# Pool mixer with tokens on partitions and banded fp32 matmuls, and a last stage that scales rows after transposing

### What does this kernel compute?

```python
POOL_WINDOWS = (2, 4, 8, 16)        # one per group of 256 features

def pool_mixer(u, w_groups, scale):
    # u (B,S,D); w_groups (G,Dg,Dg); scale (D,). Causal trailing-window mean minus token.
    uf = u.astype(jnp.float32)
    c = jnp.cumsum(uf, axis=1)
    count = jnp.arange(1, S + 1, dtype=jnp.float32)[None, :, None]
    outs = []
    for g, w in enumerate(POOL_WINDOWS):
        sl = slice(g * POOL_GROUP, (g + 1) * POOL_GROUP)
        cg = c[..., sl]
        lag = jnp.pad(cg, ((0, 0), (w, 0), (0, 0)))[:, :S]
        outs.append((cg - lag) / jnp.minimum(count, float(w)) - uf[..., sl])
    y = jnp.stack(outs, axis=2)
    z = jnp.einsum('bsgc,gcd->bsgd', y, w_groups).reshape(B, S, D)
    return z * scale

# in second_block, layer 0
h = h + 0.5 * swiglu(rmsnorm_2(h, ffn_pre_norm[0]), ...)       # ffn(1)
h = h + pool_mixer(rmsnorm_2(h, mix_norm[0]), pool_w[0], pool_scale[0])
h = h + 0.5 * swiglu(rmsnorm_2(h, ffn_post_norm[0]), ...)      # ffn(2)
# the last line, after ffn(4)
return rmsnorm_2(h, final_norm)
```

### Which lines change?

The pool products are formed with tokens on partitions: the split activations are the stationary operand, the weights the moving one, and one PSUM bank holds 128 tokens x 512 features. With tokens on partitions the norm's factor is one number per partition, so `mix0`'s sum of squares is four one-column matmuls, and ScalarE and VectorE scale four banks each into `mixed_u`. Window mean and subtraction become a banded matrix: GpSimd builds sums of shifted identities (`spans`) and VectorE the four bands, with a block of their own for the first 16 tokens. For each of the 8 feature tiles TensorE multiplies `mixed_u` (fp32) by the band in five matmuls, of 16, 128, 144, 144 and 128 columns, and VectorE scales and adds the result to xT in one operation. The shifted adds of both engines go, the groups come in the order 0 to 3, and the low split of the fourth feed-forward unit that follows moves from GpSimd to VectorE. In the last stage the transposes of xT are issued between the last down projections, multiplied by the gain as they leave PSUM, and only scaled by the row factor (four numbers per partition) at the end, two chunks each on VectorE and ScalarE. The small constant tiles move behind the big ones in SBUF, and the gaps between the other tiles change, so that nearly every tile gets another address.

```diff
@@ -70,8 +70,8 @@
 UNIT0 = [0, 8, 18, 28]
 CHUNK_OF = [0, 0, 1, 1, 1, 2, 2, 2, 3, 3, 3]
 HT = T // 2
-PAIR_ORDER = {1: [0, 1, 2, 3], 2: [0, 1, 3, 2], 3: [0, 1, 2, 3], 4: [0, 1, 2, 3]}
-PAIR_SLOT = {1: [0, 2, 3, 1], 2: [0, 1, 3, 2], 3: [0, 1, 2, 3], 4: [0, 1, 2, 3]}
+PAIR_ORDER = {1: [0, 1, 2, 3], 2: [0, 1, 2, 3], 3: [0, 1, 2, 3], 4: [0, 1, 2, 3]}
...
@@ -138,6 +137,15 @@
             return ctx.enter_context(nc.semaphore(name))
 
 
+        xT = sb("xT", [P, DT * T])
+        raw = sb("raw", [P, 2 * UNIT])
+        whi = sb("whi", [P, 2 * UNIT], F32R)
+        wlo = sb("wlo", [P, 2 * UNIT], F32R)
+        R = sb("R", [P, T])
+        acc = sb("acc", [P, T])
+        sq = sb("sq", [P, 2 * T])
+        work = sb("work", [P, 6 * T])
+        Tt, At, Ut = (work[:, 2 * j * T:2 * (j + 1) * T] for j in range(3))
...
         flex = ExitStack()
+        sb("flex_gap", [P, 56], F32, flex)
         xghi = sb("xghi", [P, DT * T], F32R, flex)
...
         flex.close()
         f2 = ExitStack()
+        fin = ExitStack()
+        ob = sb("ob", [P, TC * D], F32, fin)
+        g_row = sb("g_row", [P, D], F32, fin)
+        fin.close()
         Xhi, Xlo = [None] * 4, [None] * 4
-        x_gaps = [32, 0, 32, 0]
         for j in range(2):
-            if x_gaps[j]:
-                sb(f"x_gap{j}", [P, x_gaps[j] // 4], F32, f2)
             Xhi[j] = sb(f"Xhi{j}", [P, 7 * HT], F32R, f2)
             Xlo[j] = sb(f"Xlo{j}", [P, 7 * HT], F32R, f2)
         sxhi, sxlo = [None] * 2, [None] * 2
-        sb("sx_gap", [P, 8], F32, f2)
+        sb("sx_gap", [P, 56], F32, f2)
         sxhi[0] = sb("sxhi0", [P, 3 * 512], F32R, f2)
         sxlo[0] = sb("sxlo0", [P, 3 * 512], F32R, f2)
...
         sums = [sb(f"sums{s}", [P, 3 * 512], F32, f2) for s in range(2)]
         kept0 = sb("kept0", [P, 4 * HT], F32, f2)
-        high = ExitStack()
-        xglo_kv = sb("xglo_kv", [P, DT * T], F32R, high)
-        high.close()
-        pl = ExitStack()
-        PW = 16 + T
-        PU = sb("PU", [P, DT * PW], F32, pl)
-        PW2 = sb("PW2", [P, 4 * 2 * 2 * PW], F32, pl)
-        inv = sb("inv", [P, 4 * 16], F32, pl)
-        edges = sb("edges", [P, 4 * 2 * 16], F32, pl)
-        pl.close()
-        fin = ExitStack()
-        Z = sb("Z", [P, DT * T], F32, fin)
-        ob = sb("ob", [P, TC * D], F32, fin)
-        fin.close()
         ot = ExitStack()
         oThi = sb("oThi", [P, NH * T], F32R, ot)
         oTlo = sb("oTlo", [P, NH * T], F32R, ot)
         ot.close()
-        for j in range(2, 4):
...
         sxlo[1] = sb("sxlo1", [P, 3 * 512], F32R, f2)
+        high = ExitStack()
+        xglo_kv = sb("xglo_kv", [P, DT * T], F32R, high)
+        high.close()
+        pl = ExitStack()
+        mixed_u = sb("mixed_u", [P, TC * D], F32, pl)
+        bands = sb("bands", [P, 4 * SPAN], F32, pl)
+        spans = sb("spans", [P, 5 * SPAN], F32, pl)
+        inv = sb("inv", [P, 4 * 16], F32, pl)
+        pl.close()
+        sb("x_gap", [P, 72], F32, f2)
+        for j in range(2, 4):
+            Xhi[j] = sb(f"Xhi{j}", [P, 7 * HT], F32R, f2)
+            Xlo[j] = sb(f"Xlo{j}", [P, 7 * HT], F32R, f2)
         f2.close()
         y1 = ExitStack()
-        y1_gap = sb("y1_gap", [P, 2 * 7 * HT + 8], F32, y1)
+        y1_gap = sb("y1_gap", [P, 2 * 7 * HT], F32, y1)
...
@@ -273,6 +266,8 @@
         bank_x, bank_y, bank_d = ([banks[b] for b in pair] for pair in ((0, 3), (1, 5), (2, 6)))
         plain_banks = [[banks[0:2], banks[2:4]], [banks[5:7], [banks[7], banks[4]]]]
         first_down, later_down = (0, 1, 2, 3, 4, 5, 6, 7), (0, 1, 2, 7, 4, 3, 5, 6)
+        U_BANKS = (0, 1, 2, 7), (3, 5, 6, 0)
+        Z_BANKS = 4, 7, 5, 6
         wide = kept0[:, :]
         t_sums = [sums[0][:, p * 768:(p + 1) * 768] for p in range(2)]
...
@@ -530,10 +520,10 @@
             ffn(1)
             for u in range(2):
                 load(UB["pool"] + u, u, [(slot(raw, u, 4)[:, 2 * j:2 * j + 2, :],
-                                          A["pool_w_2"][0, POOL_ORDER[2 * u + j]].rearrange(
+                                          A["pool_w_2"][0, 2 * u + j].rearrange(
                                               "(t p) c -> p t c", p=P)) for j in range(2)])
 
-            sp.wait_ge(down_done, group_no(2, 0, 0))
+            sp.wait_ge(m7_done, strassen_no(1, FT // 2 - 1, 1) + 1)
             sp.dma_start(inv[:, :], A["inv_count"].to_broadcast([P, 4 * 16])).then_inc(inv_loaded, 16)
             ffn(2)
             dkv = kp(A["w_dkv_2"])
@@ -574,8 +564,11 @@
             column_blocks("w_o", kp(A["w_o_2"][0]), [8, 8])
             ffn(4)
 
+            sp.wait_ge(m7_done, strassen_no(4, FT // 2 - 1, 1) + 1)
+            sp.dma_start(g_row[:, :], A["final_norm_2"].rearrange("(o d) -> o d", o=1).to_broadcast([P, D])
+                         ).then_inc(g_row_loaded, 16)
             for c in range(TC):
-                sp.wait_ge(evacuated, GB["x_out"] + 2 * (c + 1))
+                sp.wait_ge((scaled_vec, scaled_act)[c % 2], c // 2 + 1)
                 sp.dma_start(out[0, c * P:(c + 1) * P, :], ob[:, c * D:(c + 1) * D]).then_inc(stored, 16)
...
             sum_squares("post_ffn", last_splits("down0", len(DOWN)))
             sum_squares("pre0")
             ffn_sums(1)
+            pool.wait_ge(m7_done, strassen_no(1, FT // 2 - 1, 1) + 1)
+            nc.gpsimd.memset(spans[:, :], 0.0).then_inc(span_added, 1)
+            pool.wait_ge(span_added, 1)
+            at_ident = span(0)[:, 16:16 + P]
+            nc.gpsimd.tensor_tensor(at_ident, at_ident, ident[:, :], ALU.add).then_inc(span_added, 1)
+            for w in range(4):
+                pool.wait_ge(span_added, 2 + w)
+                nc.gpsimd.tensor_tensor(span(w + 1)[:, 16:SPAN], span(w)[:, 16:SPAN],
+                                        span(w)[:, 16 - (1 << w):SPAN - (1 << w)], ALU.add).then_inc(span_added, 1)
             sum_squares("mix0")
-            pool.wait_ge(down_done, group_no(2, 0, 0))
-            nc.gpsimd.memset(zeros_before(PU), 0.0).then_inc(pads_ready, 1)
-            nc.gpsimd.memset(zeros_before(PW2), 0.0).then_inc(pads_ready, 1)
-            pool.wait_ge(pads_ready, 2)
-            done = 0
-            for w, taken in ((3, 4), (2, 8)):
-                if w == 2:
-                    split_lo(UB["pool"] + 3, 1)
-                pool.wait_ge(evacuated, GB["pool"] + taken)
-                for step in range(w + 1):
-                    if done:
-                        pool.wait_ge(far_step, done)
-                    window_step(nc.gpsimd, w, step).then_inc(far_step, 1)
-                    done += 1
             sum_squares("post0")
...
@@ -1081,14 +1070,22 @@
                     plain_act(1, pos, (d,))
                     square("pre0", 2 * pos + d, xT)
             ffn(1, "pre0", plain_tail("pool", "mix0", "mix_norm_2"), groups_done, GB["down0"] + 8)
-            root("mix0")
+            root("mix0", rcol[:, :], stat[:, 0:TC])
+            a.wait_ge(rstd_ready, NORM["mix0"] + 1)
             for u in range(2):
-                split_hi(UB["pool"] + u + 2, u, groups_done, GB["pool"] + 4 * (u + 1))
+                for c in (0, 2):
+                    a.wait_ge(u_done, 4 * u + c + 1)
+                    nc.scalar.activation(mixed_u[:, c * D + u * T:c * D + (u + 1) * T], banks[U_BANKS[u][c]][:, :],
+                                         ACT.Copy, scale=rcol[:, c:c + 1]).then_inc(u_act, 1)
+                split_hi(UB["pool"] + u + 2, u, u_done, 4 * (u + 1))
             for pos in range(4):
-                a.wait_ge(mixed_ready, DT if pos > 1 else 2 * pos + 2)
-                plain_act(2, pos)
-                square("post0", 2 * pos, xT, MIXED_ORDER[2 * pos])
-                square("post0", 2 * pos + 1, xT, MIXED_ORDER[2 * pos + 1])
+                for d in range(2):
+                    a.wait_ge(mixed_ready, DT if pos > 1 else 2 * pos + d + 1)
+                    plain_act(2, pos, (d,))
+                    if pos < 2:
+                        square("post0", 2 * pos + d, xT)
+            for k in range(4, DT):
+                square("post0", k, xT)
             ffn(2, "post0", plain_tail("kv", "kv_pre1", "kv_in_norm_2", dst=xghi_kv), down_done, group_no(1, 3, 8))
             split_hi(UB["kv"] + 2, 0, groups_done, GB["kv"] + 2)
...
             ffn(4, "post1", last_tail, groups_done, GB["w_o"] + 8)
-            root("final")
+            root_of(rcol[:, :], banks[2][:, 0:TC], D, final_sums, 1)
+            a.wait_ge(small_root, smalls[0])
+            a.wait_ge(rows_taken, DT)
+            for c in (1, 3):
+                nc.scalar.activation(ob[:, c * D:(c + 1) * D], ob[:, c * D:(c + 1) * D], ACT.Copy,
+                                     scale=rcol[:, c:c + 1]).then_inc(scaled_act, 1)
...
@@ -1482,6 +1484,38 @@
                         for d in range(2):
                             plain_unit(m, 1, h, pos, d)
 
+            turn_banks = (0, 1, 2, 7, 4, 3, 0, 1)
+            def turn_rows(k):
+                bank = banks[turn_banks[k]]
```

(262 more changed lines are left out.)

### What did one profiled run look like?

How to read it: one execution, slowest core, us unless ns; L and a number is a source line. 1 busy time by engine, 2 the same in 40 slices (tenths; PEclk the granted TensorE clock), 3 DMA queues, 4 the chain that set the end, 5 groups by cost and what they waited for, 6 DMA issues and landing times. The chain is left out here.

```text
span 2457.8 us, 33339 instructions
## 1 busy us (share of the span) xinstructions
PE 2362.9 (96%) x13354; PEld 2028.6 (83%) x13354; DVE 1705.4 (69%) x1637; ACT 1011.1 (41%) x1252; POOL 914.6 (37%) x464
## 2 busy tenths in 40 slices
PE   7999799999899999889999999999989999999998
PEld 6888677878679899669899879899856668798997
DVE  5787587772389678778686769687676743595774
ACT  4324344342255335444353444354433332453442
POOL 1220421221156445457356327356221201373451
PEclk9999999999999999989999999999999999999999
DMA  4221222232323332213332232332210013233321
GB/s 151 86 69 52 69 86 92 96 98 94 98 69 108 98 120 83 73 60 112 103 117 90 86 112 90 108 129 69 91 52 21 34 51 102 87 94 99 118 86 70
DMA packets 217548, 216.57 MB, mean 88 GB/s; under 512 B 10577, under 2 KB 214992, under 8 KB 217424
## 3 DMA queue, kind: packets, MB, share of 16 engines
q1 hardware_dynamic: 216880, 214.61, 27.0%
q10 hardware_dynamic: 544, 0.20, 0.0%
HBM read 212.70 MB, written 2.10 MB: 87 GB/s over the span
## 5 line engine op out<-in xcount | busy, mean ns | idle before, releaser
L1175 PE MATMUL bank<-Xhi,wlo 128*128 128x256 f32 x1152 | 324.9, 282 | 0.0
L1176 PE MATMUL bank<-Xlo,whi 128*128 128x256 f32 x1152 | 323.9, 281 | 0.0
L1177 PE MATMUL bank<-Xhi,whi 128*128 128x256 f32 x1152 | 322.4, 280 | 0.0
L619 POOL TENSOR_TENSOR sums<-raw 128x512 f32<-128x512 f32 x72 | 145.1, 2015 | 443.5 <-DMA raw<-in_ffn_post_wg_dram 164.5
L919 ACT ACTIVATE whi<-raw 128x2048 fp32r<-128x2048 f32 x72 | 138.3, 1921 | 375.0 <-PE bank L1183 252.6
L1181 PE MATMUL bank<-xghi,wlo 128*128 128x512 f32 x640 | 255.5, 399 | 27.2 <-DVE xglo L1713 21.5
L733 ACT ACTIVATE whi<-raw 128x2048 fp32r<-128x2048 f32 x82 | 156.5, 1908 | 297.6 <-PE bank L1183 282.1
L592 POOL TENSOR_TENSOR wlo<-raw,whi 128x2048 fp32r<-128x2048 f32 x25 | 120.8, 4830 | 351.3 <-ACT whi L733 351.3
L1183 PE MATMUL bank<-xghi,whi 128*128 128x512 f32 x640 | 251.1, 392 | 0.0
L1702 DVE TENSOR_TENSOR wlo<-raw,whi 128x2048 fp32r<-128x2048 f32 x57 | 133.1, 2335 | 159.1 <-ACT whi L733 159.0
L1175 PE MATMUL bank<-Xhi,sxlo 128*128 128x256 f32 x864 | 243.2, 282 | 0.0
(11 more groups left out here) (334 smaller groups left out, 6077.1 us busy)
## 6 DMA issues: line engine op xcount, KB each, us to landing
raw<-in_ffn_w_up_dram SPq DMA_DIRECT2D x22, 1024.0 KB, 4.9
raw<-in_ffn_pre_wg_dram SPq DMA_DIRECT2D x22, 1024.0 KB, 5.1
raw<-in_ffn_pre_wu_dram SPq DMA_DIRECT2D x22, 1024.0 KB, 5.2
raw<-in_ffn_post_wg_dram SPq DMA_DIRECT2D x22, 1024.0 KB, 5.2
raw<-in_ffn_post_wu_dram SPq DMA_DIRECT2D x22, 1024.0 KB, 5.1
raw<-in_ffn_pre_wd_dram SPq DMA_DIRECT2D x24, 768.0 KB, 4.2
raw<-in_ffn_post_wd_dram SPq DMA_DIRECT2D x24, 768.0 KB, 4.1
raw<-in_w_in_dram SPq DMA_DIRECT2D x14, 1024.0 KB, 4.8
```

The costliest lines, as they stand in the source:

```text
L619: nc.gpsimd.tensor_tensor(s1, a21, a22, ALU.add).then_inc(adds_done[h], 1)
L1175: nc.tensor.matmul(bank, wl, x, start=first, stop=False, skip_group_check=True)
L1176: nc.tensor.matmul(bank, w, xl, start=False, stop=False, skip_group_check=True)
L1177: return nc.tensor.matmul(bank, w, x, start=False, stop=last, skip_group_check=True)
```

### How fast was the old version?

| | before |
|---|---|
| median of 3 runs | 2459.53 us |
| range | 2458.29 to 2459.86 us |
| profiled execution | 2459.72 us |
| its span | 2457.8 us |
| busy, TensorE (matmul) | 2362.9 us, 96% |
| busy, VectorE | 1705.4 us, 69% |
| busy, ScalarE | 1011.1 us, 41% |
| busy, GpSimd | 914.6 us, 37% |
| granted TensorE clock, mean | 0.984 of full speed |

### Did it help?

Change in run time: -1.7%.

The changed kernel takes 2418.43 us (median of 4 runs, 2418.04 to 2418.72) against 2459.6 us before. The ratio is 0.9834, with a 95% interval of 0.9817 to 0.9851: 41 us less, where 16.5 us less were forecast.

What follows compares the result with a forecast made beforehand. The prediction took the kernel as bound by TensorE, except where it waits. The pool stage was to give 14.6 us, the last stage about 1.5 and the addresses nothing: 2443 us, between 2426 and 2454.

Steps and rivals of the forecast that it cites:

- The addresses: Every product: new tile addresses taken as nothing in the middle, 10 us either way in the range; no row prices them.
- The pool stage: First pool product to next feed-forward part's norm sum: shifted adds leave, 40 banded matmuls join, 49.6 us instead of 64.2.
- 10 forecast: Pool stage: 40 added banded fp32 matmuls at an estimated 0.25 us each, 10 us together.
- 34.6 were forecast: Pool stage: 144 products of 512 columns at 0.23 us, 33.6 us, and about 1 us of norm sum.
- the 5 us that were left for waits: Pool stage: about 5 us of waits for the evacuation, the first adds into xT and the splits behind them.
- The last stage: After the last residual add: 11 us left of 18.7, add pushed back some 6 us by transposes; gives about 1.5 us.
- The range: Whole kernel: between 2426 and 2454 us, with 10 us either way for the addresses.

### Why the forecast had the direction and missed the size

The kernel became 41.2 us faster, from 2459.6 to 2418.4 us. Two causes of nearly the same size made it: the pool stage, about 19 us, and the new addresses of the tiles, about 18.5 us. The new last stage gave 4 us. With the old addresses alone put back into the changed kernel it took 2436.9 us, 18.5 us more; with the new addresses alone the kernel before took 2441.2 us, 18.0 to 18.4 us less.

**The addresses: the step that failed.** The forecast took the new addresses as nothing in the likeliest case and as at most 10 us either way, because no row priced them. It had the cost wrong and, as the range was the same to both sides, left open whether they cost or give. They gave 18.5 us. They touch each matmul of the four Strassen feed-forward parts. The step from the start of one product to the next went from 0.2327 to 0.2276 us for weights in whi and wlo by chi and clo, the streamed operand of the down projections (512 columns), and from 0.1189 to 0.1167 for the same weights by Xhi and Xlo, that of the Strassen products (256 columns); the differences of all kinds times the number of products give 18.4 us. In the products of chi what counts is how the two operands lie to each other: all tiles moved together by 128 bytes changed nothing (2418.1 us), chi and clo moved by 128 bytes against the weights brought 12.4 us back (2430.8 us), about 12 of it in the products that read chi and clo, whose step became 0.2328 us, while the Strassen products kept theirs. For chi and the weights a distance that is a multiple of 256 bytes has the shorter step and one 128 bytes off it the longer. For the Strassen products the distance is not the whole account. Against whi the last two of the four Xhi slots moved from 96 to 32 bytes off a multiple of 256, and over the four feed-forward parts the step of their products with whi and wlo went from 0.1190 to 0.1167 us. But the first two slots lay 32 bytes off before and after, and their step went from 0.1185 to 0.1167 all the same, nearly half of what these products gave (slots told apart by the order in which the program issues the products). That this part comes from the addresses rests on the two runs in which all of them went back or forth; which distance makes it, or whether a product's step also hangs on its neighbours, is open, and so is why the chip does this.

The price stood in the trace before the change. In the last down projection of ffn1, at a granted clock of 1.00, TensorE forms 36 products of 512 columns with whi and wlo as weights and then 36 of the same shape with sxhi1 and sxlo1, the second slot of sxhi and sxlo. A little earlier it forms 24 with the first slot, sxhi0 and sxlo0 (first line). Timeline of TensorE in the kernel before:

```profile
992.52 0.40 PE L1181 MATMUL bank<-chi,sxlo 128*128 128x512 f32 x1
...
998.11 0.39 PE L1181 MATMUL bank<-chi,wlo 128*128 128x512 f32 x1
...
1003.66 0.39 PE L1181 MATMUL bank<-chi,wlo 128*128 128x512 f32 x1
...
1012.05 0.40 PE L1181 MATMUL bank<-chi,sxlo 128*128 128x512 f32 x1
...
1020.24 0.39 PE L1181 MATMUL bank<-xghi,wlo 128*128 128x512 f32 x1
```

The first 36 take 8.39 us, the second 36 take 8.19 us: 0.233 against 0.2275 us each. These weights, sxhi1 and sxlo1, lay a multiple of 256 bytes from chi, whi lay 128 bytes off one. Equal shape, equal clock, no wait and yet 2.4% apart: what was left to differ was which tiles were read, and the change moved these. The 24 products with the first slot, which lay 64 bytes off, take 5.59 us, 0.233 each, so it isn't the kind of weights that makes the step short. After the change whi and both slots lie a multiple of 256 bytes from chi, and the step with sxhi and sxlo is 0.2267 us.

**The pool stage: mechanism right, waits oversized.** The forecast said that TensorE waited for VectorE there, that the shifted adds leave that path and that 40 banded matmuls join it: 49.6 us instead of 64.2. It came to 45.0. The products took 12.4 us with the norm's sum, the bands 9.3 (10 forecast, from a price of 0.25 us each), the plain pairs 22.5, together 34.9 us for products and norm sums where 34.6 were forecast; the 5 us that were left for waits were 0.67, and this term is the one that was mis-sized. After the first four tiles are done, the bands of the others fill the time in which VectorE adds and splits, so that the wait before the next feed-forward part nearly vanishes, and the granted clock stays at 1.00, where it was 0.50 in the longest wait before. With it went the dearer products behind the longest wait: 0.43 us from start to start at a granted clock of 0.50, after the 16.04 us in which TensorE did nothing, against 0.23 at 1.00.

A second loss of the old form went with the GpSimd adds. Timeline of VectorE and GpSimd in the kernel before:

```profile
1029.21 2.87 POOL L417 TENSOR_TENSOR PW<-PU 128x1024 f32<-128x1024 f32 x1 [5.01 <-DVE PU L2216]
...
1030.36 1.76 DVE L2232 TENSOR_TENSOR edges<-PW,inv 128x32 f32<-128x32 f32 x1
...
1066.97 0.18 DVE L2232 TENSOR_TENSOR edges<-PW,inv 128x32 f32<-128x32 f32 x1
```

The same small operation takes 1.76 us beside a GpSimd add and 0.18 us without one, and it ends (1032.12) when the add ends (1032.08). The Trainium skill, page "SBUF — State Buffer", section "SBUF: two separate sides", has a VectorE operation with two SBUF inputs and a GpSimd operation that reads SBUF exclude each other for a whole instruction. By that rule the small operation waits for the end of the add, and the trace agrees. How much of the 19 us this was, no run shows by itself; nor was the new order of the groups tried without the bands.

**The last stage: right in form, undersized.** The forecast gave it about 1.5 us: 6 us of transposes moved ahead of the last add, 11 us left behind it. Behind it are 11.8 us, but the transposes, 28 of which stand ahead of the last add, cost 0.10 us each between the down projections, at a granted clock of 1.00, instead of the 0.22 that was read from 25 in a row at a granted clock of about 0.5 (0.52 from 2448.5 to 2454.1 us); the time from the fifth to the eighth add of the last down projection grew by about 3 us (12.4 to 15.4), not by 6. With the old last stage put back alone the kernel took 2422.5 us, 4.1 us more.

**The range.** Its lower end, 2426 us, allowed for 10 us from the addresses. With the pool stage and the last stage at their true sizes and no effect of the addresses the kernel came to 2436.9 us, inside the range; the addresses took it out.

### What carries over to other kernels?

When a change moves tiles, price the move: compare the start-to-start step of equal products on different tiles at equal clock and without waits in the trace of before, and multiply a difference by the number of such products. If equal products have different steps, try the distance between their two operands, one tile moved at a time. A price read where the granted clock is low doesn't hold for the same instruction at full clock: here a transpose took 0.22 us at a granted clock of about 0.5 and 0.10 at 1.00.

### What did the runs show of the hardware?

The step of equal fp32r products of 512 columns depended on the distance between the tile that is loaded as weights and the tile that streams: 0.2276 us with chi, the streamed operand of the down projections, a multiple of 256 bytes from the weights in whi, 0.2328 us with chi 128 bytes off, 2.3% more, at the same clock and with no record of a wait. Moving all tiles alike by 128 bytes changed nothing (2418.1 us against 2418.4). For products of 256 columns the distance between their two operands doesn't account for the whole difference. fp32 transposes of 128 columns take 0.10 us each in a packed stream at a granted clock of 1.00 (eight in 0.79 us), 0.22 us at about 0.5 in the last stage of before.
